# Dilated attention: the last two pairs' position bias is issued from ScalarE's queue instead of SyncE's

## What was changed

The block of SyncE in the attention is gone. ScalarE issues the same twelve transfers of each half: six behind the last exponentials of pair 0, six behind those of pair 1. The transfers' data, places and semaphores are the same.

```diff
-                @block.sync
-                def _(sp):
-                    for i in range(2, n):
-                        sp.wait_ge(*logits_ready[1].at(2 * (i - 1)))
-                        for y in range(2):
-                            bias_load(2 * i + y, bias[i][y], bias_loaded[i % 2].sem)
...
                         if i < n:
                             exp(i, 1)
+                        if i + 2 < n:
+                            act.wait_ge(*logits_ready[1].at(2 * (i + 1)))
+                            for y in range(2):
+                                bias_load(nc.scalar, 2 * (i + 2) + y, bias[i + 2][y], bias_loaded[i % 2].sem)
...
-                        def bias_load(h, dst, loaded):
+                        def bias_load(eng, h, dst, loaded):
                             bd = A["bias_dram"]
                             for g in range(3):
                                 src = bass.AP(bd.tensor, (16 * g + half * 8 + h) * 23 * 384 + 127, [[384 - 16, 8], [383, 16], [1, T]])
-                                nc.sync.dma_start(dst[:, g, :], src).then_inc(loaded, 16)
+                                eng.dma_start(dst[:, g, :], src).then_inc(loaded, 16)
...
-                                    bias_load(2 * i + y, bias[i][y], sig(f"bias_loaded{i}").sem)
+                                    bias_load(nc.sync, 2 * i + y, bias[i][y], sig(f"bias_loaded{i}").sem)
```

## What the kernel has to compute

```python
A_DILATED = ((128, 1), (512, 4), (2048, 16))
dist = qi + Q_BLOCK - kj
bias = bias_table[t5_bucket(dist * r)]
logits = jnp.einsum('znqhd,znkhd->znhqk', qs, kc).astype(jnp.float32)
logits = logits + bias.transpose(2, 0, 1).astype(jnp.float32)[None, None]
logits = jnp.where(valid[None, :, None], logits, NEG_INF)
m = jnp.max(logits, axis=-1, keepdims=True)
p = jnp.exp(logits - m)
denom = jnp.sum(p, axis=-1)
out = jnp.einsum('znqhk,znkhd->znqhd', p, vc.astype(jnp.float32))
```

## Baseline

| what | before |
|---|---|
| median of 3 runs, us | 1508.71 (1507.35 to 1511.42) |
| the profiled execution's own time, us | 1510.9 |
| its span, us | 1509.2 |
| TensorE busy over the span | 1410.7 us (93%) |
| ScalarE busy over the span | 496.6 us (33%) |
| TensorE busy, 920 to 940 us | 17.84 of 20 us |
| ScalarE busy, 920 to 940 us | 12.42 of 20 us |
| TensorE's granted clock, 916 to 922 us | 0.50 |
| TensorE's granted clock, 926 to 940 us | 1.00 |
| the share of the 16 DMA engines, 932 to 940 us | 0.01 |

### Profiler output for the unedited kernel

One profiled execution on the slowest core, in us unless ns is written; L12 is line 12 of the kernel. 1 busy time (PEld: TensorE's weight loads), 2 busy tenths in 40 slices (PEclk: granted clock), 3 DMA queues, 4 the chain that ended last, 5 costly groups with the idle time before them and its releaser, 6 DMA issues. The chain is left out here.

```text
span 1509.2 us, 23584 instructions
## 1 busy us (share of the span) xinstructions
PE 1410.7 (93%) x9090; PEld 766.4 (51%) x9090; DVE 736.5 (49%) x1659; ACT 496.6 (33%) x996; POOL 103.0 (7%) x258
## 2 busy tenths in 40 slices
PE   8999999997899899999888997899799998989998
PEld 4486533332365645333226885788554337755432
DVE  1468332222255545222226765675576346669534
ACT  3222221111216403111116656665613126661211
POOL 0000021110000001111102000200001102000110
PEclk9999999999999999999999999999999999999999
DMA  8996989999974269999998463335369998437996
GB/s 365 366 348 265 405 360 411 420 420 421 427 301 167 97 290 370 398 422 420 421 423 347 168 251 112 112 140 192 116 243 419 420 425 324 162 119 296 422 420 247
DMA packets 63400, 469.80 MB, mean 311 GB/s; under 512 B 7809, under 2 KB 15921, under 8 KB 18738
## 3 DMA queue, kind: packets, MB, share of 16 engines
q1 hardware_dynamic: 63282, 468.22, 76.7%
HBM read 465.42 MB, written 2.76 MB: 310 GB/s over the span
## 5 line engine op out<-in xcount | busy, mean ns | idle before, releaser
L1663 PE MATMUL PS<-ring,catT 128*32 128x512 f32 x3072 | 347.9, 594 | 11.8 <-issue 10.9
L826 PE MATMUL PS<-w_split,h_split 128*128 128x512 f32 x1152 | 270.9, 394 | 6.0 <-DVE w_split L911 5.9
L826 PEld LDWEIGHTS PS<-w_split,h_split 128*128 128x128 f32 x1152 | 214.1, 188 | 56.5 <-DVE w_split L911 8.6
L1663 PEld LDWEIGHTS PS<-ring,catT 128*32 128x32 f32 x3072 | 96.0, 110 | 227.5 <-issue 227.2
L911 DVE TENSOR_TENSOR w_split<-ring,w_split 128x512 fp32r<-128x512 f32 x192 | 132.7, 706 | 67.3 <-ACT w_split L859 67.1
L1686 PE MATMUL PS<-ring,row_place 128*32 128x512 f32 x1232 | 141.8, 593 | 14.1 <-issue 14.1
L859 ACT CAST w_split<-ring 128x512 fp32r<-128x512 f32 x192 | 118.3, 621 | 104.5 <-PE PS L826 104.1
L1873 ACT ACTIVATE row_place<-PS 128x256 f32<-128x256 f32 x48 | 18.5, 385 | 359.7 <-PE PS L1663 359.7
L508 PE MATMUL PS<-ring,catT 128*128 128x512 f32 x224 | 96.7, 592 | 1.0 <-PEq L1022 1.0
L1686 PEld LDWEIGHTS PS<-ring,row_place 128*32 128x32 f32 x1232 | 40.9, 110 | 105.0 <-issue 104.4
L1556 POOL COPY catT<-xsT 128x256 f32 x176 | 63.3, 403 | 393.0 <-PE PS L1663 385.4
(11 more groups left out here) (445 smaller groups left out, 1829.4 us busy)
## 6 DMA issues: line engine op xcount, KB each, us to landing
ring<-in_moe SPq DMA_DIRECT2D x269, 1024.0 KB, 14.3
ring<-in_w_ada SPq DMA_DIRECT2D x16, 3072.0 KB, 13.0
ring<-in_a_w_in SPq DMA_DIRECT2D x23, 2048.0 KB, 10.4
ring<-in_b_w_in SPq DMA_DIRECT2D x8, 2048.0 KB, 22.5
first_down<-in_moe SPq DMA_DIRECT2D x8, 1024.0 KB, 8.4
ring<-in_a_w_out SPq DMA_DIRECT2D x2, 3072.0 KB, 15.2
ring<-in_b_w_out SPq DMA_DIRECT2D x2, 3072.0 KB, 16.5
ring<-in_w_mem_kv SPq DMA_DIRECT2D x2, 2048.0 KB, 11.6
```

The costliest lines, as they stand in the source:

```text
L826: last = nc.tensor.matmul(PS[:, 2 * (i % 2) + t, :], hs[:, hp, k, t * P:(t + 1) * P], wk[:, (KT * i + k) % splits, wp, :], start=k == 0 an ...
L1663: last = nc.tensor.matmul(PS[lanes, 4 + i % 2, :].rearrange("p (g f) -> p g f", g=2), xf[:, i % 2, k, lanes], gate_up_weights(2 * i + q % ...
```

## A guess before measuring

The attention was taken as one ring of TensorE, ScalarE and VectorE, none running far ahead. Holds of 3.0 + 2.9 us in each half, 11.8 us for both, on about 1509 us gave 1520.5 us, range 1515 to 1526.

## Measured

Change in run time: +0.76%.

The changed kernel takes 1522.22 us (median of 8 runs, 1517.83 to 1527.52) against 1510.93 us (8 runs of the kernel before, 1502.79 to 1514.76): a ratio of 1.0076, interval 1.0058 to 1.0094, or 8.8 to 14.2 us. It is slower, by under 1%.

The account below looks back on a forecast made before the run.

Parts of the forecast that it names:

- the cost of the hold: In the attention, ScalarE's issues delay its copies and TensorE's transposes: 3.0 + 2.9 us per half, 11.8 us for both.
- SyncE's issues cost nothing before: In the attention, SyncE has no other work and its issues delay nobody, so removing them gains nothing.
- an issue on ScalarE lasts as long as on SyncE: In the attention, six issues on ScalarE take SyncE's times: 4.56 us the first time, 3.57 us the second.
- The 4.1 us: Behind pair 0's exponentials, ending at about 915.4 us, the copies of 915.38 slip to about 919.5 us.
- The cost behind pair 0: In each attention half, the transpose of 916.91 us starts at about 920, some 3 us late, counted as 3.0 us.
- The cost behind pair 1: In each attention half, copies of 925.70 us slip to 928.8, later exponentials, copies and transposes by about 2.9 us.
- nothing later in the ring gives it back: TensorE, ScalarE and VectorE wait for each other in the attention, so the full 3.0 + 2.9 us per half stays lost.
- ScalarE's gaps: In the attention, ScalarE's idle gaps are about 0.5 us each, so a block of issues doesn't fit in.
- The clock: TensorE idles longer in the attention and may be slow in a second place; nothing added, only the range widened.

## Review

### Why the prediction was right in its outcome, and where its terms were off

The forecast was 1520.5 us, 11.8 us above before, all of it from ScalarE being held in the attention; 1522.2 us was measured, 11.3 us above the kernel before. The direction, the range and the main cause were right. That the sum came out so near is luck, through errors that cancel: the cost of the hold was put too high, and the clock's was left at nothing.

**The main cause** is ScalarE's own time. Six issues of 0.6 us stand in its program between the exponentials and the copies out of PSUM, so the copies behind them are held: they start 3.2 us (once) or 2.6 us (three times) after ScalarE's last work. TensorE's transposes wait for those copies. The attention's two halves together take 8.0 us more than before in one trace of the changed kernel and 5.8 us more in a second. With the issues left on SyncE and ScalarE held by 2.57 us of useless copies in the same places, the attention took 4.9 us more and the kernel 1.0049 of before (1.0028 to 1.0071). With the issues on SyncE but as late as in the change, the attention took 0.15 us more and the kernel 1.0012 of before (0.9992 to 1.0032), which is no loss clear of the noise. The Trainium skill, in "DMA: Bandwidth & Descriptors", section "Issuing engines are not separate DMA queues", says that issuing from several engines only saves the issue time of the sequencer, "which is usually small relative to the DMA itself". The trace agrees that there was nothing more to save: the issue time here was 0.57 to 0.60 us for 128 KB, and SyncE, which has no computing to do, had it to spare. How long the transfers themselves took, these traces don't show.

**That SyncE's issues cost nothing before** was right: with SyncE's issues begun about 1 us later than before, the attention's time did not change.

**That an issue on ScalarE lasts as long as on SyncE** was right (0.58 to 0.60 us against 0.57 to 0.59 us), apart from the very first on ScalarE's queue, 1.17 us; SyncE's first six had a slow one too, the last, with 1.46 us. But the prediction had the hold begin when the second exponential ends. The issues begin beside it, at 916.31 us when it starts at 916.36 us, so its 0.9 us hides part of them: the copies began 3.2 us and 2.6 us behind ScalarE's last work, instead of 4.1 us and 3.6 us. The 4.1 us are also not what the prediction's own terms give: 4.56 us of issues from 915.4 us on end at 920.0 us, not at 919.5 us.

**The cost behind pair 0**, put at 3.0 us per half, was 2.6 us in the first half and 1.1 us in the second of the changed kernel's first trace, by the start of the last values of pair 0 after the table load. In the second half the clock was back in time for more of the work behind the wait: the next scores took 0.98 us and not 1.23 us. The stretch at granted clock 0.50 lasted 10.2 us in the first half, from 916.7 us on, and 6.8 us in the second; before, it lasted 6.8 us in both.

**The cost behind pair 1**, put at 2.9 us per half, was 2.0 and 2.2 us, and 1.2 us where the clock stayed up. Here the step that failed is "nothing later in the ring gives it back". Before, ScalarE waited about 0.5 us for TensorE ahead of each set of copies; those waits vanished ahead of two sets and took up part of the hold. ScalarE's gaps are also not all of 0.5 us, as the prediction read them: ahead of the exponential at 923.24 us it idled 1.64 us. But that wait is for VectorE's logits, which came later as well, so it absorbed nothing (1.67 us after the change). How much a turn can absorb was seen with only three of the six issues on ScalarE: they ended 1.7 and 1.2 us behind the exponential, and both halves together took 0.9 us more.

**The clock**, to which the prediction gave a wider range and no term, went with more than half of the loss in the traces, by an estimate from the numbers that follow (about 8.4 of 14.5 us in one, 7.6 of 12.5 us in the other). With the issues behind both pairs on ScalarE, TensorE met further stretches at granted clock 0.50: a second one in the attention, behind pair 1, in three of the four halves of the changed kernel's two traces (about 1 us each); one at the start of the projection after the first half (1.4 to 1.5 us, in both traces and with ScalarE held by copies, in none of the other five); and more in the attention of the last layer and behind it, some 230 us later (2.8 and 2.0 to 2.4 us). Outside the two halves this came to 6.5 and 6.6 us in the two traces. With the attention it gives 14.5 and 12.5 us, the first just above the interval of 8.8 to 14.2 us that the runs give and the second within it.

The executions that were timed bear this out as far as they can, as each has its mean granted clock. The changed kernel's 18 had 0.979 on average. The kernel before, in the 43 for which it is known, had 0.985; the kernels with late issues on SyncE and with one head's issues on ScalarE, which lost next to nothing, had 0.984 and 0.985. The three kernels with the issues behind one pair only, or with the copies, had 0.983. Over a span of 1508 and 1520 us, 0.985 and 0.979 differ by an estimated 8 to 9 us of full clock, which is what the clock can have cost on average at most. A single execution is not a safe measure of it: the kernel before alone ranged from 0.979 to 0.989.

What stays open: how a hold in the attention changes the granted clock 230 us later. Code, data and work there are the same. The last layer's attention and what follows took 3.7 to 5.2 us more in all five traces in which ScalarE was held by six issues or by the copies, at one place or at both, and 0.3 us more at most in the two with late issues or three issues. The slow stretch began 2.2 and 2.3 us after that attention's table load in the two traces of the changed kernel, and 7.5 to 7.9 us after it in the other three. This goes with the hold, but one trace for each kernel (two for the changed one) shows no mechanism. Whether the time at which a stage begins decides it, and not the hold itself, was not tested. The loss in the attention doesn't rest on it.

### What to carry to other kernels

An issue is work of the engine whose queue it is in: price it by its row (0.6 us here), and put it where that engine has a wait as long, or on an engine that computes nothing. In a ring of engines that wait for each other, a hold costs less than its length, as the waits ahead of the next few instructions absorb some of it: with three issues behind each of two pairs the attention's halves took 0.9 us more in all, with six 6 to 8 us. And when a wait of a few us is put on TensorE, look at the granted clock in all that follows, not only where the wait is.

### What the runs showed of the hardware that was not expected

- ScalarE's queue issued a transfer beside the exponential that stands ahead of it in the program: the first issue began at 916.31 us, the exponential ran from 916.36 to 917.28 us.
- Issues made from two queues at once were slower, mainly ScalarE's: beside three on SyncE, its second and third took up to 0.84 us instead of 0.58 us, and the very first 1.42 us instead of 1.17 us. SyncE's three took 1.84 to 1.89 us together instead of 1.78 us.
- The same program can have a different count of slow stretches at the same place: the changed kernel's first half took 44.52 us in one execution and 42.52 us in another, with identical issue times.
